# Rotary embedding: exchanging halves with VectorE's partition shuffle in place of a permutation matmul

**Trace summary.** How to read it: one execution, slowest core, us unless ns; L and a number is a source line. 1 busy time by engine, 2 the same in 40 slices (tenths; PEclk the granted TensorE clock), 3 DMA queues, 4 the chain that set the end, 5 groups by cost and what they waited for, 6 DMA issues and landing times.

```text
span 1516.9 us, 23712 instructions
## 1 busy us (share of the span) xinstructions
PE 1498.5 (99%) x9361; PEld 1312.0 (86%) x9361; DVE 1054.5 (70%) x1363; ACT 808.7 (53%) x1066; POOL 29.1 (2%) x58
## 2 busy tenths in 40 slices
PE   8999999999999999999999999999999999999998
PEld 8988988888888889998988888888889988888886
DVE  7999766667666576877766567666575866856566
ACT  7877553434444454766544445544445765544443
POOL 2011000000000001000000000000001000000000
PEclk9999999999999999999999999999999999999999
DMA  9432555557465675434645666365773625546653
GB/s 260 136 95 102 174 174 194 194 191 245 160 205 174 212 225 156 153 112 114 216 144 194 194 222 220 112 221 183 232 225 108 190 77 155 192 142 200 207 173 109
DMA packets 207020, 265.04 MB, mean 175 GB/s; under 512 B 14187, under 2 KB 176357, under 8 KB 206949
## 3 DMA queue, kind: packets, MB, share of 16 engines
q1 hardware_dynamic: 206884, 264.04, 54.3%
q10 hardware_dynamic: 64, 0.02, 0.0%
HBM read 262.99 MB, written 1.05 MB: 174 GB/s over the span
## 4 chain that ended last, share of the span: by engine, by line
PE 93%; DVE 4%; ACT 2%; DMA 0%; issue 0%; SPq 0%; DVEq 0%; ACTq 0%
PE bank L471 49%; PE bank L525 23%; PE bank L529 12%; PE bank L2140 2%; DVE wl L438 1%; PE bank L2154 1%; PE bank L1488 1%; PE bank L2169 1%; ACT wh L431 1%; PE bank L886 1%; PE bank L1475 1%; DMA raw<-w_in 0%; PE bank L2144 0%; DVE rstd L1028 0%; PE bank L2171 0%; PE bank L2177 0%
## 5 line engine op out<-in xcount | busy, mean ns | idle before, releaser
L438 DVE TENSOR_TENSOR wl<-raw,wh 128x2048 fp32r<-128x2048 f32 (+4 forms) x238 | 512.9, 2169 | 176.8 <-ACT wh L431 175.2
L431 ACT CAST wh<-raw 128x2048 fp32r<-128x2048 f32 (+4 forms) x238 | 428.2, 1812 | 107.5 <-PE bank L471 105.1
L525 PE MATMUL bank<-u_parts,wh 128*128 128x512 f32 x1520 | 379.9, 392 | 0.1
L525 PEld LDWEIGHTS bank<-u_parts,wh 128*128 128x128 f32 x1520 | 276.4, 189 | 52.4 <-issue 0.8
L471 PE MATMUL bank<-u_parts,wh 128*128 128x256 f32 (+1 forms) x1344 | 252.0, 288 | 1.0 <-DVE wl L438 0.8
L529 PEld LDWEIGHTS bank<-u_parts,wl 128*128 128x128 f32 x1520 | 207.3, 190 | 14.8
L471 PEld LDWEIGHTS bank<-u_parts,wh 128*128 128x128 f32 (+1 forms) x1344 | 208.1, 190 | 5.9 <-issue 4.5
L529 PE MATMUL bank<-u_parts,wl 128*128 128x256 f32 x1520 | 211.9, 282 | 0.0
L471 PE MATMUL bank<-u_parts,wl 128*128 128x256 f32 (+1 forms) x672 | 189.7, 282 | 0.0
L471 PE MATMUL bank<-wh,hh 128*128 128x512 f32 x440 | 172.2, 391 | 0.5
L471 PE MATMUL bank<-wl,hh 128*128 128x512 f32 x440 | 171.8, 391 | 0.0
(11 more groups left out here) (378 smaller groups left out, 1779.8 us busy)
## 6 DMA issues: line engine op xcount, KB each, us to landing
raw<-ffn_wg SPq DMA_DIRECT2D x44, 1024.0 KB, 5.3
raw<-ffn_wu SPq DMA_DIRECT2D x44, 1024.0 KB, 5.3
raw<-ffn_wd SPq DMA_DIRECT2D x44, 1024.0 KB, 5.0
raw<-w_ff SPq DMA_DIRECT2D x32, 1024.0 KB, 5.3
raw<-w_in SPq DMA_DIRECT2D x28, 1024.0 KB, 5.8
raw<-w_out SPq DMA_DIRECT2D x12, 1024.0 KB, 5.0
raw<-w_gate SPq DMA_DIRECT2D x8, 1024.0 KB, 5.7
raw<-w_in SPq DMA_DIRECT2D x16, 512.0 KB, 7.1
```

The costliest lines, as they stand in the source:

```text
L431: ins = act.copy(dst, src)
L438: ins = dve.tensor_tensor(dst, src, upper.bitcast(F32), ALU.subtract)
L525: return pe.matmul(two(bank[b + f]), slab_view(wh, slot, KD, WCOLS)[:, k, f * P:(f + 1) * P], u_parts[:, k, :, :], start=k == 0, stop=Fals ...
```

**Timings so far.**

- time, median of 3 (lowest to highest): 1518.96 us (1518.82 to 1519.04)
- span of the profiled execution: 1516.9 us
- TensorE matmul (PE) busy: 1498.5 us, 99%
- VectorE (DVE) busy: 1054.5 us, 70%
- ScalarE (ACT) busy: 808.7 us, 53%
- chain that ended last, by engine: PE 93%, DVE 4%, ACT 2%
- permutation matmul, L2130 PE: 16 records, median 591 ns, two to a matmul

**Computes.**

```python
def token_mixer(x, w_in, ...):
    q, k, v ... = rms_norm / split of x @ w_in           # first attention ("MLA"): not changed
    qn = partial_rope(q_n.reshape(B, T, NSA_HEADS, NSA_HD), cos_n, sin_n)
    kvs = kv_n.reshape(B, T, 6, NSA_KV_HEADS, NSA_HD)
    k_c = partial_rope(kvs[:, :, 0], cos_n, sin_n)
    k_s = partial_rope(kvs[:, :, 2], cos_n, sin_n)
    k_w = partial_rope(kvs[:, :, 4], cos_n, sin_n)
    o_n = nsa_attention(qn, k_c, kvs[:, :, 1], k_s, kvs[:, :, 3], k_w, kvs[:, :, 5], gates, ...)
    y = sigmoid(gate_m) * (o_m @ w_proj_mla) + sigmoid(gate_n) * (o_n @ w_proj_nsa)
    return y @ w_out
```

**Patch.** The permutation matmul, its table and its semaphore go away. VectorE exchanges the halves itself with `stream_shuffle`, from `rope_raw` in SBUF to `rope_tmp` in SBUF: `SWAP` gives, for each of 32 partitions of a group, the partition to take (0..15 exchanged by 8, 16..31 as they are), and the sine table is zero on the rows that do not turn. `rope_tmp` is then multiplied in place.

```diff
         NROPE = 4
         RAW_AT = (1, 2, 2, 3)
-        B7 = NROPE + 2
+        B7 = 2
+        SWAP = [(r + ROT_N // 2) % ROT_N if r < ROT_N else r for r in range(32)]
...
-        def pe_perm(pe, l, r):
-
-            n = NROPE * l + r
-            pe.wait_ge(lin2[r % 2], 8 * l + RAW_AT[r])
-            pe.wait_ge(bank7_free, B7 * l + r + 1)
-            if n == 0:
-                pe.wait_ge(rope_in, 16)
-            w = T if r == 2 else 2 * T
-            raw_ = rope_raw[r % 2]
-            pe.matmul(bank[7][:, 0:w], perm_n, raw_[:, 0:w // T, :], start=True, stop=True).then_inc(perm_done, 1)
...
-                if 3 <= i:
-                    pe_perm(pe, l, i - 3)
...
             mm.then_inc(used[slot], 1)
-            pe_perm(pe, l, 3)
             pe.wait_ge(small_out, vt + 1)
...
             bc = lambda t_: t_.rearrange("p (a t) -> p a t", a=1).to_broadcast([P, w, T])
-            dve.wait_ge(perm_done, n + 1)
-            dve.tensor_tensor(rope_tmp[:, 0:w, :], two(bank[7])[:, 0:w, :], bc(sin_n), ALU.mult).then_inc(bank7_free, 1)
+            if n == 0:
+                dve.wait_ge(rope_in, 16)
+            dve.wait_ge(lin2[r % 2], 8 * l + RAW_AT[r])
+            tmp_ = rope_tmp[:, 0:w, :]
+            link(dve.stream_shuffle(tmp_, rope_raw[r % 2][:, 0:w, :], SWAP))
+            link(dve.tensor_tensor(tmp_, tmp_, bc(sin_n), ALU.mult))
             link(dve.tensor_tensor(o, rope_raw[r % 2][:, 0:w, :], bc(cos_n), ALU.mult))
-            dve.wait_ge(bank7_free, B7 * l + r + 2)
-            dve.tensor_tensor(o, o, rope_tmp[:, 0:w, :], ALU.add).then_inc(rope_done, 1)
+            dve.tensor_tensor(o, o, tmp_, ALU.add).then_inc(rope_done, 1)
             dve.wait_ge(rope_done, n + 1)
```

More of the change, by code:

```diff
@@ L88, in rope @@
         c, s = np.ones((rows, T), np.float32), np.zeros((rows, T), np.float32)
-        perm = np.zeros((rows, rows), np.float32)
         half = rot // 2
@@ L95, in rope @@
             s[a + half:a + rot] = sin.T
[L96 to L101, removed]
+        return c, s
+    cn, sn = rope(ROT_N, P, (0, HD))
+    cm, sm = rope(ROPE_M, P, (0, HD))
     sm[QK_M:] = sm[HD:QK_M]
     steps = np.broadcast_to(np.arange(T, dtype=np.float32), (P, T))
-    return np.concatenate([cn, sn, cm, sm, pn, pm, steps], axis=1)
+    return np.concatenate([cn, sn, cm, sm, steps], axis=1)
 def plan():
@@ L1179, in steps_and_c @@
         def steps_and_c(sp):
-            sp.dma_start(steps_t[:, :], a["shape_tables"][:, 4 * T + 2 * P:]).then_inc(ssm_in, 16)
+            sp.dma_start(steps_t[:, :], a["shape_tables"][:, 4 * T:]).then_inc(ssm_in, 16)
             for i, nm in enumerate(("C_re", "C_im")):
@@ L2017, in hybrid_ssm_attention_kernel @@
         cos_n, sin_n, cos_m, sin_m = (tables[:, i * T:(i + 1) * T] for i in range(4))
-        perm_n, perm_m = tables[:, 4 * T:4 * T + P], tables[:, 4 * T + P:4 * T + 2 * P]
         q_n = shared[:, 0:1024].rearrange("p (h t) -> p h t", h=HPG)
@@ L2046, in hybrid_ssm_attention_kernel @@
         kpe_rot = small[HD:QK_M, 768:1024]
-        (rope_in, perm_done, rope_done, m_read, m_sined, m_roped, km_k, km_pe, x_blocks, x_sum, chid_in, w2_done, ctok_in, ctok_t, w2_read, cs_done, cs_shift, cs_exp, cs_ready, ct_done, ct_taken, a_done, max_done, exp_done, p_ready, t_done, t_taken, o_done, o2_half, o2_taken, bank7_free, tok_done, out_dve, out_done) = mk(
-            "rope_in", "perm_done", "rope_done", "m_read", "m_sined", "m_roped", "km_k", "km_pe", "x_blocks", "x_sum", "chid_in", "w2_done", "ctok_in", "ctok_t", "w2_read", "cs_done", "cs_shift", "cs_exp", "cs_ready", "ct_done", "ct_taken", "a_done", "max_done", "exp_done", "p_ready", "t_done", "t_taken", "o_done", "o2_half", "o2_taken", "bank7_free", "tok_done", "out_dve", "out_done")
+        (rope_in, rope_done, m_read, m_sined, m_roped, km_k, km_pe, x_blocks, x_sum, chid_in, w2_done, ctok_in, ctok_t, w2_read, cs_done, cs_shift, cs_exp, cs_ready, ct_done, ct_taken, a_done, max_done, exp_done, p_ready, t_done, t_taken, o_done, o2_half, o2_taken, bank7_free, tok_done, out_dve, out_done) = mk(
+            "rope_in", "rope_done", "m_read", "m_sined", "m_roped", "km_k", "km_pe", "x_blocks", "x_sum", "chid_in", "w2_done", "ctok_in", "ctok_t", "w2_read", "cs_done", "cs_shift", "cs_exp", "cs_ready", "ct_done", "ct_taken", "a_done", "max_done", "exp_done", "p_ready", "t_done", "t_taken", "o_done", "o2_half", "o2_taken", "bank7_free", "tok_done", "out_dve", "out_done")
         lin2 = [sem("in_read0"), sem("in_read1")]
@@ L2095, in b2_sp @@
                 sp.wait_ge(y_done, ST)
-                sp.dma_start(tables[:, 0:4 * T + 2 * P], a["shape_tables"][:, 0:4 * T + 2 * P]).then_inc(rope_in, 16)
+                sp.dma_start(tables[:, 0:4 * T], a["shape_tables"][:, 0:4 * T]).then_inc(rope_in, 16)
             b2_ffn_sp(sp, l, "fa")
@@ L2282, in b2_pe @@
                       start=True, stop=True).then_inc(w2_done, 1)
-            pe.wait_ge(bank7_free, B7 * l + NROPE + 1)
+            pe.wait_ge(bank7_free, B7 * l + 1)
             pe.matmul(bank[7][0:HEADS * N_CMP, T:T + HD], chid[1], cmp_w2[:, l, 1, 0, :], start=True, stop=True).then_inc(w2_done, 1)
```

**Predicted.** TensorE was taken to bound the kernel, busy 99% of the span, with VectorE nearly as tight. Of 3.3 us per layer about 0.95 was left, 1.5 us in two layers after the attention's start: 1517.5 us, range 1513.8 to 1520.0.

**After the run.** New time over old: 1.0034, so close to no change.

The changed kernel takes 1524.45 us (median of 6 runs, 1522.55 to 1525.34) against 1518.89 us (1518.77 to 1519.12): a ratio of 1.0034, with a 95% interval of 1.0024 to 1.0045. It is slower by about 5.6 us. The profiled execution took 1525.34 us, with a span of 1523.4 us, 6.5 us more than the span of before.

The account below looks back on a forecast made before the run.

Parts of the forecast that it names:

- the lower part of the first gate slab: VectorE, layer 0: ready at about 633.45 us instead of 633.18, with TensorE there some 3 us earlier and standing until then.
- the list of who waits behind the third rope: Third rope about 1.35 us later; ScalarE's gather hangs on it, VectorE's next addition on the gather, then the gate slab.
- the work that is taken from TensorE: Four permutation matmuls per layer: three at 0.86 us, one at 0.43, about 0.3 of wait; 3.3 us, 6.6 in both.
- a shuffle costs about what a product costs: VectorE's ropes: a shuffle of the same shape put at about 0.7 us, 0.4 us for the narrow one.
- the delay of the ropes: VectorE falls back 0.7 us in each of two ropes, 0.4 in the third, wins back 0.49: about 1.35 us later.
- The rival that the prediction named: Shuffle at 1.2 us pushes the gate slab's lower part past 634.40; about 1521 us; slower by over 0.2%: chance 0.11.

**Why the prediction was wrong.**

It forecast a small gain, 1518.96 to 1517.5 us with a range of 1513.8 to 1520.0; the kernel takes 1524.45 us, 5.6 us more than before. Its argument was this: the four permutation matmuls of a layer give TensorE 3.3 us back (6.6 us in both layers); VectorE, with a shuffle more in each of the four rotary embeddings ("ropes"), has the lower part of the first gate slab ready a little later; TensorE waits for that, and about 0.95 us per layer is left.

**The main cause.** The changed ropes take longer on VectorE. ScalarE's gather of the key blocks waits for the third of them, and ScalarE can't go on to its next work before the gather is done. In its order a rounding of 1.90 us, four copies of 2.05 us and then the copy of a compression sum stand behind the gather, and TensorE needs that copy before it may begin the second of these sums. In the kernel before, the copy was ready at 630.4 us and TensorE came to it at 631.4 us. In the changed kernel it is ready at 632.7 us, and TensorE, which has less to do, comes at 629.3 us. It stands 3.45 us, and the granted clock falls from 1.0 to 0.5 (2.4 to 1.2 GHz) during the stand or soon after it and stays there for some of the next work. With only ScalarE's copy put ahead of the rounding and the four copies, and all shuffles as they are, the kernel took 1519.29 us; with only matmuls whose products nobody reads put into the stand, so that the clock stayed at 1.0, it took 1520.92 us.

**The step that failed: the list of who waits behind the third rope.** The prediction followed the gather to VectorE's next addition and from there to the gate slab, and took that slab's lower part for what TensorE waits for. It left out that the gather delays ScalarE's own next work too, and that TensorE waits for the end of that. The lower part was forecast for 633.45 us and was ready at 634.5 us (634.1 without the 0.4 us by which the two profiled executions differ already where the stage begins, 594.79 and 595.21 us), but TensorE came to it only at 638.2 us. The rows of the kernel before showed the path through ScalarE with only 1.0 us to spare; the change took 1.9 us from the one end (a later copy) and 2.5 us from the other (an earlier TensorE), both without these 0.4 us. With the shuffles left out altogether TensorE still stood 1.6 us for the copy, and the kernel took 1516.80 us, a gain of 2.2 and not of 6.6 us. The path that the prediction did follow lies close behind: with ScalarE's copy put ahead, the lower part was ready 0.15 us before TensorE began the slab.

**Nearly right: the work that is taken from TensorE.** The prediction put it at 3.3 us per layer, 0.86 us for a wide matmul. With the fourth matmul alone exchanged for a shuffle the kernel gained 1.8 us in two layers, 0.9 each. One reading was off: the wait of 0.34 us for VectorE stands in front of the 1.10 us of the second matmul and not in them, so by the trace of layer 0 the four and the wait took nearer 3.6 us.

**Right: a shuffle costs about what a product costs.** It took 0.73 us on 128x512 against an estimate of 0.7, and loading the mask 0.01 to 0.02 us. The Trainium skill, VectorE: DVE Perf Modes, section on the perf-mode tier table, has the shuffle at the single rate whatever the data, like a float32 `tensor_tensor`; the trace agrees (medians 734 and 692 ns).

**Mis-sized: the delay of the ropes.** The prediction added 0.7 us to a wide rope; it grew by 0.9 (2.04 to 2.94 us from the start of the first rope to the next instruction). In the kernel before, the second product started 0.60 us after the first, which read PSUM and was not waited for. Now each operation is waited for before the next, and they start 0.73 to 0.76 us apart; whether the wait or the place of the data makes the difference no run shows. So the third rope ends not 1.35 but 1.9 us later (623.45 to 625.76 us, less the same 0.4 us).

**Not thought of: the clock.** The prediction forecast a stand of TensorE, but no term of its sum was for the clock. From the chain, the second compression sum, the key products, the four small matmuls on the finished sums, and the first gate slab took 1.93, 2.86, 0.69 and 6.14 us in layer 0, against 1.01, 1.63, 0.37 and 5.83 us before: 2.8 us more. In layer 1 they took 1.08, 2.48, 0.69 and 6.20 us, 1.6 us more. That is 4.4 us in the profiled execution, the slowest of the six; with the clock held up by matmuls whose products nobody reads the median fell by 3.5 us. The Trainium skill, TensorE: Matmul & The Clock Gate, Part 1, says that the gate sets the array's clock to 1.2 or 2.4 GHz by how busy it has been; the trace agrees, with 0.50 granted behind a stand of 3.45 us and 1.00 behind one of 1.6 us.

**The sum as measured.** Per layer the change brings TensorE to the second compression sum 2.5 us earlier: the matmuls that are gone, less a new wait of 0.5 to 0.6 us for a slab's lower part to which TensorE comes too early, and some restarting. There it stands 3.45 us for ScalarE. That is 0.9 us lost per layer, 1.8 us in both; the kernel with the clock held up is 1.9 us slower than before. The half clock adds the rest, 2.8 us in layer 0 and 1.6 us in layer 1 of the profiled execution.

**The rival that the prediction named,** a shuffle dearer than a product that pushes the gate slab's lower part back, gives the right side for a wrong reason: the shuffle cost 0.73 us, not 1.2, and the lower part was ready 3.7 us before TensorE took it up.

**What to carry to other kernels.**

Before work is taken from a busy TensorE and given to another engine, list everything that waits behind the slower operation: not only its reader, but all that the reader does next in its own order, down to each copy for which TensorE waits, with its slack in the trace. An earlier TensorE uses up that slack too: here it took more of it (2.5 us) than the later copy did (1.9 us). A wait of TensorE can cost more than its own length, in the work behind it: here the stands of 3.45 us brought the clock to half and cost 1.6 to 2.8 us more, and those of 1.6 us did not. The same exchange can be a gain at one place (the rope behind the gather, 1.8 us) and a loss at another.

**What the runs showed of the hardware that was not expected.**

A stand of 3.45 us in each layer was followed by a half-granted clock for about 6 us of work in layer 0 and for about 3 us in layer 1, so equal stands did not cost the same. In layer 0 the clock fell about 0.7 us before the work came back, in layer 1 about 1.5 us after, when TensorE was busy again. The six runs of the changed kernel, with mean granted clocks between 0.995 and 0.998, lie between 1522.55 and 1525.34 us, a spread of 2.8 us, and the fastest has the highest clock. In the kernels without that stand the runs of one kernel lay within 0.8 us of each other. Matmuls whose products nobody reads, put into the stand, made the program faster by 3.5 us.
